# Transposed compressed scores, two vectors moved beside down projections, scaled rows turned plainly, constant products in waits

## The diff under test

- The compressed scores are computed transposed: 8 products with 32 stationary columns (two heads by 15 keys, padded) and 256 moving columns, each into a quarter of the partitions of one bank, in place of 16 with 128 stationary and 30 moving columns. ScalarE copies the bank, TensorE turns it by four transposes. A semaphore of its own (`k_pair_ready`) lets the scores start before the value blocks are written.
- The four products with the values go to four banks in place of two. The turns of the rotated queries are split in two halves, with the scores between. VectorE's steps of the vectors 6 to 9 there are 2, 2, 2, 2 in place of 4, 4, 4 (the rest falls into the attention). The wait for the banks of the values stands behind the first scores of the attention.
- The vectors 24 and 25 stream between the units of the two ffn1 down projections, no more behind the first two gate outputs.
- In the four norms VectorE scales the rows themselves, 512 columns at a time, into left_tmp, and TensorE turns these by plain transposes; row_scale is gone.
- Products of constants (`fill`) are added at four places: 1 and 4 near the start, 5 within output "nsa 2", 5 ahead of the third turn of the norm before ffn1.

```diff
--- before.py
+++ after.py
@@ -54,7 +54,8 @@
 EARLY_Z, EARLY_Z_PAIR = ("nsa", 4), 1
 HP = 4
 BEHIND = 20
-CMP_ADA = (4, 4, 4)
+CMP_ADA = (2, 2, 2, 2)
+CMP_WIDTH = 32
 DIL_MASK = ((0, 6, "window"), (6, 11, 4), (11, 16, 16))
 N_LEVELS = 6
 HALF = P // 2
@@ -328,16 +329,24 @@
     gated = {0: ("gated",), 1: ("gated",)}
     s = []
 
-    def ffn(name, up, down, adas):
+    def ffn(name, up, down, adas, within_down):
         for j in range(FFN_OUTS):
             s.append(("gemm", (name + "_up", j),
                       column_units([(up, 256 * j, 256), (up, D_FF + 256 * j, 256)], 512, KC), dve))
             if j in adas:
                 s.append(ada(adas[j]))
         for j in range(2):
-            s.append(gemm(name + "_down", j, down, 512 * j, 512, gated, FC))
-
-    ffn("ffn1", A["w_ffn1_up_2"][0], A["w_ffn1_down_2"][0], FFN_ADAS["ffn1"])
+            if not within_down:
+                s.append(gemm(name + "_down", j, down, 512 * j, 512, gated, FC))
+                continue
+            n, places = within_down[j]
+            big = column_units([(down, 512 * j, 512)], 512, FC)
+            order = [((name + "_down", j), unit) for unit in big]
+            for place, unit in reversed(list(zip(places, ada(n)[2]))):
+                order[place:place] = [(("ada", n), unit)]
+            s.append(("beside", [key for key, _ in order], [unit for _, unit in order], gated))
+
+    ffn("ffn1", A["w_ffn1_up_2"][0], A["w_ffn1_down_2"][0], FFN_ADAS["ffn1"], ((24, (3, 4, 5, 6)), (25, (2, 3, 4, 5))))
     w = A["w_in_2"][0]
     for j in range(6):
         s.append(gemm("qkv", j, w, 3 * CONV_A + 512 * j, 512, act))
@@ -349,8 +358,6 @@
         s.append(gemm("z", j, w, Z_AT + 512 * j, 512, act))
     for j in range(4):
         s += [gemm("gate", j, w, BA_AT + GATE_W * (j + 1), GATE_W, act)]
-        if j < 2:
-            s.append(ada(24 + j))
     for j in range(2):
         s.append(gemm("a_out", j, A["w_a_out_2"][0], 512 * j, 512, dve, CONV_A // P))
     s += [ada(26), ada(27)]
@@ -358,7 +365,7 @@
         s.append(gemm("b_out", j, A["w_b_out_2"][0], 512 * j, 512, dve))
     for j in range(2):
         s.append(gemm("mix_out", j, A["w_out_2"][0], 512 * j, 512, gated))
-    ffn("ffn2", A["w_ffn2_up_2"][0], A["w_ffn2_down_2"][0], FFN_ADAS["ffn2"])
+    ffn("ffn2", A["w_ffn2_up_2"][0], A["w_ffn2_down_2"][0], FFN_ADAS["ffn2"], ())
     return s
 
 
@@ -441,7 +448,6 @@
         gate_row = sb("gate_row", [P, 2, D])
         y_gated = xn[:, 0, :].rearrange("p (t n) -> p t n", t=2)
         left_tmp = sb("left_tmp", [P, 2, 512])
-        row_scale = sb("row_scale", [P, TT, P])
         parts_at = nc.sbuf_base
         assert parts_at % LINE == 0
         w_parts = sb("w_parts", [P, 2 * SPLIT * UNIT], F32R)
@@ -1020,28 +1026,29 @@
 
             mean_dve(dve, layer, tt)
             dve.wait_ge(rstd_ready, 2 * layer + tt + 2)
-            r = stat_at(layer, 2, tt)
+            r, r2, second, src = stat_at(layer, 2, tt), None, {}, x
             if layer == 1:
+                src = GAINS[layer][2]
                 a, b, r2 = [stat_at(layer, f, tt, True) for f in range(3)]
                 link(dve.tensor_scalar(b, b, a, r, ALU.add, ALU.mult))
                 dve.tensor_scalar(b, b, r, EPS, ALU.mult, ALU.add).then_inc(gained_mean, 1)
                 dve.wait_ge(gained_rstd, tt + 1)
-                ins = dve.tensor_scalar(row_scale[:, tt, :], ident, r, r2, ALU.mult, ALU.mult)
-            else:
-                ins = dve.tensor_scalar(row_scale[:, tt, :], ident, r, None, ALU.mult)
-            ins.then_inc(scale_ready, 1)
+                second = {"op1": ALU.mult}
+            for h, half in enumerate((A_HALF, B_HALF)):
+                if tt:
+                    dve.wait_ge(left_lo, LEFT_AT[f"norm{layer + 1}", h] + 1)
+                dve.tensor_scalar(left_tmp[:, h, :], src[:, tt, half], r, r2, op0=ALU.mult, **second).then_inc(scale_ready, 1)
 
         def norm_turn(pe, layer, tt, h):
 
             name, b = f"norm{layer + 1}", 2 * tt + h
             i = TURN_AT[name, b]
             await_turns_read(pe, TURNS[i - 2][0], [TURNS[i - 2][1]])
-            pe.wait_ge(scale_ready, 2 * layer + tt + 1)
-            src = GAINS[layer][2] if layer == 1 else x
+            if (layer, b) == (1, 2):
+                fill(pe, turn_bank(name, b), 5)
+            pe.wait_ge(scale_ready, 4 * layer + b + 1)
             for c in range(4):
-                at = (4 * h + c) * P
-                mm = pe.matmul(turn_bank(name, b)[:, c * P:(c + 1) * P], src[:, tt, at:at + P], row_scale[:, tt, :],
-                               start=True, stop=True)
+                mm = pe.transpose(turn_bank(name, b)[:, c * P:(c + 1) * P], left_tmp[:, h, c * P:(c + 1) * P], ident)
             mm.then_inc(turned, 1)
 
         def shift_left_act(act, layer, tt, h):
@@ -1098,7 +1105,7 @@
             shift_left_act(act, layer, 1, 1)
             if layer == 1:
                 for tt in range(TT):
-                    act.wait_ge(scale_ready, 2 * layer + tt + 1)
+                    act.wait_ge(scale_ready, 4 * layer + 2 * tt + 1)
                     act.activation(x[:, tt, :], GAINS[layer][2][:, tt, :], ACT.Copy,
                                    scale=stat_at(layer, 2, tt)).then_inc(x_scaled, 1)
 
@@ -1203,7 +1210,8 @@
         w2v = nsa.take(2, DH)
         hidT = nsa.take(2, 2, G * NCMP)
         hid_rep = nsa.take(2, G, HG, NCMP)
-        k_pair = nsa.take(G, 2 * NCMP)
+        k_pair = nsa.take(G, CMP_WIDTH)
+        turned_scores = hid_parts.rearrange("p v n -> p (v n)")
         v_blocks = nsa.take(G, HG, DH)
         s_cmp = late.take(TT, NH, NCMP)
         p_cmp = late.take(TT, NH, NCMP)
@@ -1237,13 +1245,15 @@
                 free = bank[0] if grp == self.groups - 1 else bank[4 + grp % 2]
                 return free.rearrange("p (t h d) -> p t h d", t=TT, h=HP)
 
-            def pe(self, pe, products, n_products, lead=0):
+            def pe(self, pe, products, n_products, lead=0, first_turn=lambda: None):
 
                 n, done = len(self.items), 0
                 for p in range(self.steps + 2):
                     for part in range(4):
                         if part == 0 and p < self.steps:
                             self.scores(pe, p)
+                        if (p, part) == (1, 0):
+                            first_turn()
                         j = 2 * p - 2 + part // 2
                         if part % 2 == 0 and 0 <= j < n:
                             self.turn_probs(pe, j)
@@ -1369,7 +1379,9 @@
         hid_copied, hid_turned, pads_cleared = sem("hid_copied"), sem("hid_turned"), sem("pads_cleared")
         HID_AT = 384
         cmp_kv_done, cmp_kv_read = sem("cmp_kv_done"), sem("cmp_kv_read")
+        k_pair_ready, turned_scored, turned_copied = sem("k_pair_ready"), sem("turned_scored"), sem("turned_copied")
         cmp_scored, cmp_shifted, cmp_exp = sem("cmp_scored"), sem("cmp_shifted"), sem("cmp_exp")
+        PV_BANKS = (bank[6], bank[7], bank[4], bank[5])
         cmp_pv_done, cmp_pv_read = sem("cmp_pv_done"), sem("cmp_pv_read")
         o_added = sem("o_added")
         z_silu = sem("z_silu")
@@ -1474,11 +1486,13 @@
                     ins = dve.tensor_copy(hid_rep[:, c, g, :, :], src[:, g:g + 1, :].broadcast_to([P, HG, NCMP]))
             ins.then_inc(hidden_spread, 1)
             read_turns("dve", "qp", lambda b: qpT[:, 2 * b:2 * b + 2, :].rearrange("p c t -> p (c t)"), range(2, 4))
+            stream_to("dve", plan.outputs["nsa", 4][1][3])
             dve.wait_ge(cmp_kv_done, 1)
             for odd in range(2):
                 rows_of = slice(DH * odd, DH * odd + DH)
-                dve.tensor_copy(k_pair[rows_of, :, odd * NCMP:(odd + 1) * NCMP],
-                                bank[6][rows_of, 256:256 + G * NCMP].rearrange("p (g n) -> p g n", g=G))
+                ins = dve.tensor_copy(k_pair[rows_of, :, odd * NCMP:(odd + 1) * NCMP],
+                                      bank[6][rows_of, 256:256 + G * NCMP].rearrange("p (g n) -> p g n", g=G))
+            ins.then_inc(k_pair_ready, 1)
             for g in range(G):
                 n = HG * NCMP
                 ins = dve.tensor_tensor(v_blocks[0:n, g, :, :],
@@ -1489,15 +1503,15 @@
             ins.then_inc(cmp_kv_read, 1)
 
             read_turns("dve", "qr", lambda b: qrT[:, 2 * b:2 * b + 2, :].rearrange("p c t -> p (c t)"), range(4))
-            stream_to("dve", plan.outputs["nsa", 4][1][3])
             some_ada(CMP_ADA[0])
 
             dve.wait_ge(cmp_scored, 1)
             for tt in range(TT):
-                mask = C("mask_cmp").rearrange("p (t n) -> p t n", t=TT)[:, tt:tt + 1, :]
-                ins = dve.tensor_tensor(s_cmp[:, tt, :, :],
-                                        bank[6][:, tt * NH * NCMP:(tt + 1) * NH * NCMP].rearrange("p (h n) -> p h n", n=NCMP),
-                                        mask.broadcast_to([P, NH, NCMP]), ALU.add)
```

(70 more changed lines are left out.)

## The program it belongs to

```python
def adaln_norm(x, c, g, w_ada, b_ada):
    mod = jax.nn.silu(c) @ w_ada + b_ada
    shift, scale, gate = jnp.split(mod, 3, axis=-1)
    h = rms_norm(x, g) * (1.0 + scale[:, None, :]) + shift[:, None, :]
    return h, gate[:, None, :]

# inside nsa_mixer: 16 heads in 2 groups, 15 compressed keys (n_cmp) of each group
    k_cmp = compress(k_c, pe_k, ck_w1, ck_w2)
    v_cmp = compress(v_c, pe_v, cv_w1, cv_w2)
    s_cmp = jnp.einsum('btghd,bngd->btghn', q_plain, k_cmp) * scale
    p_cmp = masked_softmax(s_cmp, cmask[None, :, None, None, :])
    o_cmp = jnp.einsum('btghn,bngd->btghd', p_cmp.astype(v_cmp.dtype), v_cmp)
    ...
    o = gates[..., 0:1] * o_cmp + gates[..., 1:2] * o_slc + gates[..., 2:3] * o_win
    return (o * jax.nn.silu(z)) @ w_out

# second block
    u = _modulate(_rmsnorm(h, norm_ffn1[l]), sh1, sc1)
    h = h + 0.5 * g1 * _swiglu(u, w_ffn1_up[l], w_ffn1_down[l])
    u = _modulate(_rmsnorm(h, norm_mix[l]), sh2, sc2)
    h = h + g2 * _hybrid_mixer(u, ...)
    u = _modulate(_rmsnorm(h, norm_ffn2[l]), sh3, sc3)
    h = h + 0.5 * g3 * _swiglu(u, w_ffn2_up[l], w_ffn2_down[l])
```

## Where the time went without the edit

| | |
|---|---|
| median of 3 runs | 1164.83 us (1161.23 to 1166.47) |
| profiled execution | 1161.59 us, its span 1159.8 us |
| PE (TensorE products) | 1094.3 us busy, 94% |
| PEld (weight loads) | 915.7 us, 79% |
| DVE (VectorE) | 847.8 us, 73% |
| ACT (ScalarE) | 549.7 us, 47% |
| POOL (GpSimd) | 147.3 us, 13% |
| DMA | 221.57 MB, mean 191 GB/s |
| mean granted TensorE clock | 0.989 |

### Profiler output for the unedited kernel

How to read it: one execution, slowest core, us unless ns; L and a number is a source line. 1 busy time by engine, 2 the same in 40 slices (tenths; PEclk the granted TensorE clock), 3 DMA queues, 4 the chain that set the end, 5 groups by cost and what they waited for, 6 DMA issues and landing times. The chain is left out here.

```text
span 1159.8 us, 19535 instructions
## 1 busy us (share of the span) xinstructions
PE 1094.3 (94%) x7462; PEld 915.7 (79%) x7462; DVE 847.8 (73%) x1435; ACT 549.7 (47%) x989; POOL 147.3 (13%) x108
## 2 busy tenths in 40 slices
PE   5799899899999999999999999999999999999997
PEld 5677588687787788878778887889989777888886
DVE  5776788798897899965499956847577667855554
ACT  1253466543665533444477754543241445545442
POOL 0020131122422000001000002005051220000020
PEclk9999999999999999999999999999999999999999
DMA  8876444478764699965455563840102355965551
GB/s 319 275 257 217 145 135 158 164 235 293 244 210 162 200 343 338 343 226 184 144 188 184 165 213 96 303 164 26 52 12 66 115 175 167 325 192 172 200 178 57
DMA packets 143390, 221.57 MB, mean 191 GB/s; under 512 B 10851, under 2 KB 66616, under 8 KB 143170
## 3 DMA queue, kind: packets, MB, share of 16 engines
q1 hardware_dynamic: 140532, 216.39, 56.6%
q10 hardware_dynamic: 2765, 3.93, 1.1%
HBM read 219.24 MB, written 1.05 MB: 190 GB/s over the span
## 5 line engine op out<-in xcount | busy, mean ns | idle before, releaser
L574 ACT CAST w_parts<-ring 128x1024 fp32r<-128x1024 f32 (+2 forms) x288 | 289.7, 1036 | 233.3 <-DMA ring<-in_w_ffn_up 73.4
L579 DVE TENSOR_TENSOR w_parts<-ring,w_parts 128x1024 fp32r<-128x1024 f32 (+2 forms) x276 | 338.7, 1265 | 82.9 <-ACT w_parts L574 76.6
L620 PE MATMUL bank<-w_parts,lhs_hi 128*128 128x512 f32 (+2 forms) x960 | 381.6, 398 | 13.1 <-issue 5.8
L622 PE MATMUL bank<-w_parts,lhs_lo 128*128 128x512 f32 (+2 forms) x960 | 373.2, 389 | 0.0
L635 PE MATMUL bank<-w_parts,lhs_hi 128*128 128x512 f32 (+2 forms) x960 | 261.2, 390 | 5.0 <-DVE w_parts L579 5.0
L620 PEld LDWEIGHTS bank<-w_parts,lhs_hi 128*128 128x128 f32 x960 | 181.5, 189 | 54.4 <-issue 11.2
L635 PEld LDWEIGHTS bank<-w_parts,lhs_hi 128*128 128x128 f32 x960 | 178.6, 189 | 43.7 <-DVE w_parts L579 9.3
L622 PEld LDWEIGHTS bank<-w_parts,lhs_lo 128*128 128x128 f32 x960 | 181.7, 189 | 32.0 <-issue 1.0
L768 DVE SCALAR_TENSOR_TENSOR ada_acc<-ring,c_act,ada_acc 128x512 f32<-128x512 f32 x203 | 159.1, 784 | 13.1 <-DMA ring<-in_ada_w 3.3
L620 PE MATMUL bank<-w_parts,up_hi 128*128 128x512 f32 x176 | 68.7, 390 | 0.0
L622 PE MATMUL bank<-w_parts,up_lo 128*128 128x512 f32 x176 | 68.5, 389 | 0.0
(11 more groups left out here) (365 smaller groups left out, 1347.3 us busy)
## 6 DMA issues: line engine op xcount, KB each, us to landing
ring<-in_w_ffn_up SPq DMA_DIRECT2D x176, 256.0 KB, 4.2
ring<-in_w_ada SPq DMA_DIRECT2D x72, 512.0 KB, 5.4
ring<-in_ada_w SPq DMA_DIRECT2D x48, 512.0 KB, 4.8
ring<-in_w_ffn_down SPq DMA_DIRECT2D x44, 512.0 KB, 4.4
ring<-in_w_in SPq DMA_DIRECT2D x44, 512.0 KB, 4.6
ring<-in_dil_w_in SPq DMA_DIRECT2D x32, 512.0 KB, 4.4
ring<-in_nsa_w_in SPq DMA_DIRECT2D x20, 512.0 KB, 4.7
ring<-in_w_in SPq DMA_DIRECT2D x20, 416.0 KB, 4.6
```

Of the source, the lines that this page charges most:

```text
L574: eng.copy(hi, raw).then_inc(hi_ready, 1)
L579: eng.tensor_tensor(lo, raw, hi.bitcast(F32), ALU.subtract).then_inc(lo_ready[who], 1)
L620: pe.matmul(b, x_hi, w, start=(k0 + k == 0), stop=False)
L622: mm = pe.matmul(b, x_lo, w, start=False, stop=False)
```

## Expected

The prediction took TensorE, busy 94% of the span, as the bound. Branch 7, norms 4, vectors 1.5 and constants 0.5 sum to 13 us saved, so 1152 us, between 1145 and 1162 us.

## Timing with the edit

Faster: a run takes 0.81% less time than it did.

| | before | after |
|---|---|---|
| median | 1162.47 us (7 runs, 1159.98 to 1166.47) | 1152.12 us (7 runs, 1147.59 to 1158.57) |
| ratio | | 0.9919, 95% interval 0.9898 to 0.994 |
| profiled execution, its span | 1161.59, 1159.8 us | 1154.79, 1153.0 us |
| TensorE, weight loads, VectorE busy | 1094.3, 915.7, 847.8 us | 1084.3, 904.6, 856.6 us |
| mean granted TensorE clock | 0.989 | 0.998 |

The kernel became 0.81% faster, 0.6 to 1.0%. (The medians differ by 10.3 us; the ratio, which the parts further down are taken from, makes it 9.4 us.) TensorE is busy 10 us less, VectorE 9 us more. By the durations of VectorE's instructions, the scaling in the norms takes 5.6 us more and the vectors' steps, the same 222 in number, take 7.9 us more, as more of them stand beside a GpSimd instruction (see the end); its splits take 2.0 us less.

What follows compares the result with a forecast made beforehand.

Steps and rivals of the forecast that it cites:

- Where the limit lies: Whole kernel: TensorE is busy 94% of the span, so only less TensorE work, less waiting or a higher clock saves time.
- The compressed branch: Compressed attention: cheaper scores and products 1 us, four banks 4 us, clock 2 us; 7 us saved in sum.
- the wait and the slow products behind it: Compressed attention, value products: four banks remove the 2.68 us wait and most of the slow 3.66 us; 4 us.
- The scores with their turns: Compressed attention: half as many products, 8 of 256 columns, and four turns at 0.65 us, about 3 us together; 1 us saved.
- The fewer vector steps on VectorE: Compressed attention: 8 vector steps for 12 help VectorE's reads; no size given.
- The clock: Stretch of 100 to 131 us, mean granted clock 0.83: denser work gives 2 us back.
- The norms: Sixteen norm turns made plain: 8 us of TensorE time, counted half for VectorE's extra scaling; 4 us saved.
- The vectors beside the down projections: Vectors 24 and 25 leave a DMA-heavy stretch for one where TensorE is full: 1 to 2 us of waits go.
- The constant products: Placed in waits: perhaps 1 us of clock back, little cost where the wait is long enough; 0.5 us in the sum.
- The sum: Whole kernel: 7 + 4 + 1.5 + 0.5 = 13 us saved, so 1152 us.
- The other side: VectorE's scaling and the moved vectors delay weight parts, TensorE waits, 1.2 GHz stretches come; 1168 us; chance of slower 0.04.

## Looking back

### Why the time fell in the range, and which terms were mis-sized

The kernel went from 1162.47 to 1152.12 us, 10.3 us by the medians and 0.81% or 9.4 us by the ratio, against a forecast of 1152 us. The main cause is the new order and form of the compressed branch. With the branch alone put back, the other parts kept, the kernel was only 0.29% faster than before, so 6.0 us of the 9.4 were gone; in its trace 5.7 us. The rest is spread over the vectors' new place (2.5 us in the traces, 3.9 by the times), the four norms (2.6 us by the times, 3.0 to 3.4 in the traces) and the constant products (0.9 us by the times). Of these smaller parts only that of the vectors reaches its uncertainty of some 3.5 us; the traces carry the others. That the time agrees with the forecast of 1152 us to 0.1 us is luck: the forecast took 13 us off 1164.83 us, the median of three runs, while seven runs of the kernel before have a median of 1162.47 us, and its terms missed to both sides.

- **Where the limit lies.** The prediction took TensorE, busy 94% of the span, for the limit, so that only less work, fewer waits or a higher clock count. That held: TensorE has 10.0 us less busy time and the span outside the delta rule stage, which the change does not touch, is 10.5 us shorter, though VectorE is busy 9 us longer.
- **The compressed branch, said to be worth 7 us (1 for the scores, 4 for the wait and the slow products behind it, 2 for the clock).** Measured 6. The inner sizes were in part wrong. The scores with their turns were taken for 3 us and are 1.07 + 0.60, in place of 4.23; together with the clock that they keep, their form is worth 3.8 us in the traces and 2.2 by the times. The value products with their wait took 8.2 us (1.89, a wait of 2.68, and 3.66) and take 3.61, which is 4.6 us for the 4 forecast, less a new wait of 1.23 us for the probabilities. The fewer vector steps on VectorE, which had no price, are worth 2.6 us in the traces and 2.8 by the times. Up to the attention's first scores the lead grew by 10.6 us, of which 4.5 us are gone at the attention's end, a term that the sum did not have.
- **What was given back.** 2.1 us go in the first three rounds of the attention's scores. The first scores now stand ahead of VectorE's reads of the value products, so an earlier start of these is not an earlier start of VectorE's chain: the second pair waits 2.39 us. This reading is from the order of the kernel and its waits and was not tested alone. The other 2.4 us go behind the ninth round. They go with the steps that the change moves into the attention: all five traced kernels that leave 24 steps to it lose 2.3 to 2.4 us there, the three that leave 20 lose nothing there. In the former four of the steps take 2.3 to 2.7 us beside a GpSimd instruction, in place of 0.48 or 0.75 (below); in the latter one does, of 1.3 to 1.6 us. No run tells the count from these meetings. With the steps kept in the branch the kernel was nevertheless 2.8 us slower, as the attention started 3.5 us later and its first rounds ran in part at 1.2 GHz.
- **The clock, said to give 2 us back.** Right in kind. With the old form of the scores alone put back TensorE was busy 21.00 of 21 us and its granted clock fell all the same, to a mean of 0.84; in the changed kernel it is 1.00. So the fall came with the old form, and no wait of TensorE stood in the 11 us ahead of it; the prediction counted the clock on denser work in general and not on the form of the scores. What the clock gave back was not measured by itself; 1.3 us is the estimate for the stretch behind the scores (3.9 us of later start less 2.6 us of shorter passes).
- **The norms, said to be worth 4 us: half of 8 us, since VectorE scales more.** The mechanism was right and the size too high: with the scaled identity back the kernel lost 2.6 us. In the first norm each of the four turns gains 0.3 to 0.45 us, 1.4 us in all, since four pipelined passes give back about 0.4 us and not the 0.48 that the joint lengths of 1.13 and 0.65 suggest; at the wait behind the last turn 0.47 us go to VectorE. The gain there is 0.9 us; the others gain 0.5, 0.9 and 0.8 us against the kernel before.
- **The vectors beside the down projections, said to remove 1 to 2 us of waits at no cost.** Right, and a little low: waits of 0.77 and 1.34 us in the gate outputs are gone, 2.5 us in the traces, and the down projections, with DMA at 0.94 and VectorE at 14.27 of 20 us, kept TensorE busy 20.00 of 20 us.
- **The constant products, 1 us of clock at little cost, entered as 0.5 us.** 0.9 us by the times, uncertain by 3.5, so not told from nothing. The ones at the start make the next products faster by 1.4 us and the following wait for a weight part takes all of it; the five in the norm before ffn1 hold off a stretch at 1.2 GHz that cost 0.9 us in the trace without them.
- **The sum, 13 us, against 10.3.** The branch brought 1 us less than its term, the norms about 1.2 less, the vectors 1 more and the constants 0.4 more. And 1.6 us are lost in the dilated attention, from 320 us on, for which the sum had no term. Their cause is open. What the traces show from 285 to 345 us is vector steps standing beside GpSimd. Beyond their usual length they take 5.2 us in the kernel before and 6.7 us in the changed one. In the two runs that lost 2 us more there (with the norms put back, and without the constants) they take 9.9 us, and TensorE stops for 1.4 us; no run isolated this. The four parts by the times add up to 13.4 us where the whole is 9.4, which their uncertainties allow.
- **The other side did not come**: it said that VectorE's extra work would delay weight parts and bring stretches at 1.2 GHz. The changed kernel's record of the clock has one such stretch before its last 10 us, where the kernel before had five.

### To carry to other kernels

Where an engine is busy all the time, look at what its instructions are: here 32 passes of 30 columns cost 4.2 us and the products behind them ran at 1.2 GHz; swapping the operands, so that the moving side is long, took 3.8 us off the trace even with a copy and four turns. Move vector work from a stretch where DMA is at its limit and TensorE waits to one where the chain of products hides it. And count a lead only where the chain that it feeds is ahead too: work placed first in a list starts early, but the next wait takes the lead back if another engine was the limit. Work moved out of one stage has a price in the next: here four vector steps went with 2.4 us of loss in the attention.

### What the runs showed of the hardware

**Narrow passes in quarters overlap.** The 16 passes of 256 columns with 32 stationary columns, each written to a quarter of the partitions, take 1.07 us together, while one lasts 379 ns in the record (the line's instructions in the changed kernel: ns min/median/max, first and last start):

```profile
L1839 PEld LDWEIGHTS bank<-arena x16: 106/110/110, 105.5 to 106.0; 128*32 128x32 f32 x16
L1839 PE MATMUL bank<-arena x16: 379/379/403, 105.5 to 106.2; 128*32 128x256 f32 x16
```

Four of them, one for each quarter, start 7 ns apart, and the next four start 216 ns after the first four. A float32 pass of the same 256 columns over the whole array starts 216 ns after the one before it: the ten passes of the constant products in the changed kernel take 2.32 us.

```profile
42.53 2.32 PE L1115 MATMUL bank<-const 128*128 128x256 f32 x10
```

So four narrow passes take the time of one wide one. The Trainium skill, TensorE: Matmul & The Clock Gate, Part 3 (packing small matmuls), says that matmuls on different tiles of the array run at the same time; the trace agrees, at a factor of four by the starts.

**A VectorE step can stand still beside GpSimd.** First step of a vector in the changed kernel, all engines:

```profile
121.07 2.37 POOL L585 TENSOR_TENSOR w_parts<-ring,w_parts 128x1024 fp32r<-128x1024 f32 x1 [23.25 <-ACT w_parts L580]
...
121.12 2.60 DVE L768 TENSOR_SCALAR ada_acc<-ring,c_act 128x512 f32<-128x512 f32 x1
```

The same instruction took 0.48 us at 108.28 us. It started 0.05 us after GpSimd's and ended 0.28 us after it. Three later steps in the attention, of the kind that takes 0.75 us, do the same, such as

```profile
155.50 2.36 POOL L585 TENSOR_TENSOR w_parts<-ring,w_parts 128x1024 fp32r<-128x1024 f32 x1
155.73 2.68 DVE L774 SCALAR_TENSOR_TENSOR ada_acc<-ring,c_act,ada_acc 128x512 f32<-128x512 f32 x1
```

The Trainium skill, SBUF — State Buffer, "SBUF: two separate sides", says that the two engines share a port pair by an exclusive lock that is held for a whole instruction, and that VectorE needs the pair for an operation in a two-port mode or with two inputs in SBUF. The later steps have two such inputs, and the trace agrees: each ended 0.5 to 0.6 us after GpSimd's. Whether the first one runs in a two-port mode the trace does not say; its 2.60 us would fit that.

**Dense small products stop behind instruction packets.** In the delta rule stage instruction packets of 16 KB start every 3.4 to 6.2 us in the densest parts. The four stops of the changed kernel's trace, each released by "issue", end 2.3 to 2.5 us after the start of such a packet (times in us, from the packets and the timeline):

```
packet starts   794.69   860.03   868.93   873.98
stop begins     795.44   860.80   870.21   875.19
products go on  797.20   862.32   871.25   876.45
```

The trace of the kernel before has about as many packets in the stage (21, against 20) and no such stop among these products. The traces of four of the experiments have five more such stops of 1.00 to 1.56 us in the stage, and each ends 2.4 to 2.6 us after the start of a packet. Over eight traces the stage, with the same code in each, took 131.6 to 139.0 us, more than any part of this change is worth. The stops are not all of that spread, as the three traces without one of them took 131.6, 135.3 and 136.0 us. That the packets are TensorE's code is inferred from their place and number and was not tested. The Trainium skill, Advanced Engine Details and Errata, "ISA Cache", gives cache lines of 16 KB, 256 instructions, in 32 KB, or 128 KB on TensorE, which fits the size of the packets. By its 256 instructions for a packet, the 5196 products and weight loads of TensorE in the stage would fill 20.3 packets, as an estimate; the trace has 20.
